# Summing the high and low parts of the expert gates inside PSUM, by two products of 128 columns

**Profiler page.** One profiled execution on the slowest core, in us unless ns is written; L12 is line 12 of the kernel. 1 busy time (PEld: TensorE's weight loads), 2 busy tenths in 40 slices (PEclk: granted clock), 3 DMA queues, 4 the chain that ended last, 5 costly groups with the idle time before them and its releaser, 6 DMA issues.

```text
span 4030.7 us, 67791 instructions
## 1 busy us (share of the span) xinstructions
PE 3966.3 (98%) x21108; PEld 3332.3 (83%) x21108; DVE 3283.2 (81%) x5720; ACT 2210.8 (55%) x3915; POOL 1106.1 (27%) x1021
## 2 busy tenths in 40 slices
PE   8999999999999999999999999999999999999998
PEld 8978899888888877777779899988888887777776
DVE  6467677985999877999879987688689997777776
ACT  5446544555666655555564465455556665555554
POOL 4100010000122266666620002000012225666662
PEclk9999999999999999999999999999999999999999
DMA  6534655676666688898875544666666668888885
GB/s 225 176 115 143 199 177 189 212 219 206 205 199 198 200 300 287 283 333 310 307 239 179 176 159 153 194 202 213 219 191 199 198 202 280 291 288 305 286 289 185
DMA packets 319525, 899.44 MB, mean 223 GB/s; under 512 B 38256, under 2 KB 105584, under 8 KB 316016
## 3 DMA queue, kind: packets, MB, share of 16 engines
q1 hardware_dynamic: 285728, 812.75, 62.0%
q0 software_dynamic: 28672, 67.27, 5.2%
q10 hardware_dynamic: 4944, 17.06, 1.2%
HBM read 846.61 MB, written 50.33 MB: 223 GB/s over the span
## 4 chain that ended last, share of the span: by engine, by line
PE 90%; DVE 6%; ACT 2%; DMA 1%; issue 1%; DVEq 0%; ACTq 0%; SPq 0%
PE psum L459 12%; PE psum L461 11%; PE psum L460 11%; PE psum L515 9%; PE psum L517 9%; PE psum L516 9%; PE psum L1838 5%; PE psum L1839 5%; PE psum L1840 5%; DVE sb_w_lo L2443 3%; PE psum L2030 2%; PE psum L2032 2%; PE psum L2031 2%; PE psum L450 2%; PE psum L525 1%; DMA sb_raw<-in_v 1%
## 5 line engine op out<-in xcount | busy, mean ns | idle before, releaser
L2119 ACT CAST sb_w_hi<-sb_raw 128x512 fp32r<-128x512 f32 x2736 | 1691.9, 622 | 1536.6 <-PE psum L517 503.8
L2443 DVE TENSOR_TENSOR sb_w_lo<-sb_raw,sb_w_hi 128x512 fp32r<-128x512 f32 x2736 | 1916.4, 733 | 668.5 <-ACT sb_w_hi L2119 660.7
L459 PE MATMUL psum<-sb_w_hi,sb_act_hl 128*128 128x512 f32 x2048 | 800.2, 391 | 5.2 <-DVE sb_w_lo L2443 4.9
L461 PE MATMUL psum<-sb_w_lo,sb_act_hl 128*128 128x512 f32 x2048 | 799.2, 390 | 0.0
L460 PE MATMUL psum<-sb_w_hi,sb_act_hl 128*128 128x512 f32 x2048 | 798.2, 390 | 0.0
L515 PE MATMUL psum<-sb_w_hi,sb_act_hl 128*128 128x512 f32 x1792 | 707.3, 395 | 10.0 <-DVE sb_w_lo L2443 8.4
L517 PE MATMUL psum<-sb_w_hi,sb_act_hl 128*128 128x512 f32 x1792 | 698.0, 390 | 0.0
L516 PE MATMUL psum<-sb_w_lo,sb_act_hl 128*128 128x512 f32 x1792 | 697.6, 389 | 0.0
L2376 POOL TENSOR_TENSOR sb_work<-sb_scratch,sb_work 128x512 f32 x128 | 173.3, 1354 | 1400.0 <-ACT sb_scratch L589 1400.0
L459 PEld LDWEIGHTS psum<-sb_w_hi,sb_act_hl 128*128 128x128 f32 x2048 | 384.8, 188 | 86.8 <-DVE sb_w_lo L2443 6.2
L1838 PE MATMUL psum<-sb_act_hl,sb_w_hi 128*128 128x256 f32 x1488 | 429.4, 289 | 26.5 <-DVE sb_w_lo L2443 13.8
(11 more groups left out here) (396 smaller groups left out, 4828.9 us busy)
## 6 DMA issues: line engine op xcount, KB each, us to landing
sb_raw<-in_u SPq DMA_DIRECT2D x512, 512.0 KB, 3.7
sb_raw<-in_v SPq DMA_DIRECT2D x512, 512.0 KB, 5.0
sb_raw<-in_w_z SPq DMA_DIRECT2D x82, 512.0 KB, 3.8
sb_raw<-in_w_gates SPq DMA_DIRECT2D x64, 512.0 KB, 3.6
acts_mid<-sb_up_acts SPq DMA_DIRECT2D x124, 256.0 KB, 5.0
sb_raw<-in_w_proj SPq DMA_DIRECT2D x56, 512.0 KB, 4.2
sb_raw<-in_w_q SPq DMA_DIRECT2D x48, 512.0 KB, 3.9
sb_raw<-in_w_branch SPq DMA_DIRECT2D x32, 512.0 KB, 4.1
```

The source lines that it names most:

```text
L459: pe.matmul(ps, h, w_hi[:, c, :], start=k == 0, stop=False)
L461: return pe.matmul(ps, h, w_lo[:, c, :], start=False, stop=k == 15)
L2119: act.copy(w_hi[:, c, :], raw[:, 2 * par + c // 2, (c % 2) * 512:(c % 2) * 512 + 512]).then_inc(hi_ready, 1)
L2443: dve.tensor_tensor(w_lo[:, c, :], raw[:, 2 * par + c // 2, (c % 2) * 512:(c % 2) * 512 + 512], w_hi[:, c, :].bitcast(F32), ALU.subtract). ...
```

**Starting point.**

- median time of three executions: 4036.17 us
- the profiled execution: 4032.52 us, its span 4030.7 us
- TensorE busy: 3966.3 us, 98% of the span
- VectorE busy: 3283.2 us, 81%
- ScalarE busy: 2210.8 us, 55%
- GpSimd busy: 1106.1 us, 27%
- chain that ended last: TensorE 90%, VectorE 6%, ScalarE 2%
- granted TensorE clock: 0.998 of full speed, over the span

**Computes.**

```python
def peer_ffn(h, w_q, sub_keys, u_emb, v_emb):        # block 1; block 2 has the same form
    def one_block(xb):
        ...
        top_s, pos = lax.top_k(cand_s, PEER_TOPK)                    # 16 of 256, for each of 8 heads
        expert = jnp.take_along_axis(cand_i, pos, axis=-1)           # i1 * 128 + i2
        g = jax.nn.softmax(top_s, axis=-1)
        u = u_emb[expert]
        a = jax.nn.gelu(jnp.einsum('thkd,td->thk', u, xb).astype(jnp.float32), approximate=False)
        coef = (g * a).astype(xb.dtype)
        return jnp.einsum('thk,thkd->td', coef, v_emb[expert])
    ...
```

**Modification.** The two parts of a group now go to the same 128 PSUM columns: for each token one product with the high part starts the sum and a second one with the low part is added to it. Both use the same stationary matrix `slot_hot`. ScalarE copies the sum once. The copy of the low half, its buffer, the additions on GpSimd and the semaphore `gate_out` are gone; a group uses one PSUM bank of its two.

```diff
@@ 
-        gate_low = scratch[:, 0:2, :].rearrange("p a b -> p (a b)").rearrange("p (n t) -> p n t", t=4)
@@ 
         def hot_bank(half):
 
-            return psum[:, 4 + 2 * half:6 + 2 * half, :].rearrange("p b (j q n) -> p (b j) q n", q=2, n=P)
+            return psum[:, 4 + 2 * half, :].rearrange("p (j n) -> p j n", n=P)
@@ 
                 for j in range(4):
-                    mm = pe.matmul(hot_bank(half)[:, j, :, :], slot_hot[:, 4 * half + j, :], gate_hot[:, 4 * half + j, :, :],
-                                   start=True, stop=True)
+                    for part in range(2):
+                        mm = pe.matmul(hot_bank(half)[:, j, :], slot_hot[:, 4 * half + j, :], gate_hot[:, 4 * half + j, part, :],
+                                       start=part == 0, stop=part == 1)
                 mm.then_inc(hot_used, 1)
@@ 
             def gather(g, half, _):
                 act.wait_ge(hot_used, g + (h0 + 1))
-                act.copy(gate_e[:, :, bass.ds(g * 4, 4)], hot_bank(half)[:, :, 0, :].rearrange("p t n -> p n t"))
-                if not isinstance(g, int) or g or blk == 2:
-                    act.wait_ge(gate_out, g + h0)
-                act.copy(gate_low, hot_bank(half)[:, :, 1, :].rearrange("p t n -> p n t")).then_inc(parts_out, 1)
+                act.copy(gate_e[:, :, bass.ds(g * 4, 4)], hot_bank(half).rearrange("p t n -> p n t")).then_inc(parts_out, 1)
@@ 
-            dve.wait_ge(gate_out, GROUPS * blk)
@@ 
-                def add_low(g, half):
-                    pool.wait_ge(parts_out, g + (GROUPS * blk + 1))
-                    e = gate_e[:, :, bass.ds(g * 4, 4)]
-                    pool.tensor_tensor(e, gate_low, e, ALU.add).then_inc(gate_out, 1)
-
-                tiles(pool, 0, GROUPS, add_low)
-                pool.wait_ge(gate_out, GROUPS * (blk + 1))
+                pool.wait_ge(parts_out, GROUPS * (blk + 1))
```

More of the change, by code:

```diff
@@ L315, in build_two_blocks @@
         slots_done, slots_ready = sem("slots_done"), sem("slots_ready")
-        hot_ready, hot_used, gate_out = sem("hot_ready"), sem("hot_used"), sem("gate_out")
+        hot_ready, hot_used = sem("hot_ready"), sem("hot_used")
         hot_equal, parts_out = sem("hot_equal"), sem("parts_out")
```

**Outcome.** New time over old: 1.0136, so slower.

The changed kernel takes 4087.97 us (median of four executions, 4087.77 to 4091.89), against 4034.89 us for the kernel before beside it: a ratio of 1.0136, 95% interval 1.0121 to 1.0151. That is 53 us slower. The time lies inside the predicted range of 4055 to 4240 us, near its lower end; the predicted 4211 us was 123 us too high.

A forecast was written before the change was run, and what follows sets the result against it. TensorE was taken to bound the kernel where the change acts; 128 groups at 1.37 us more each gave 175 us on top of about 4034 us, and 4211 us was predicted, range 4055 to 4240 us.

The forecast's parts named there:

- TensorE paces the stretch: Around the 128 groups TensorE's products follow each other without a gap, four products of 256 columns taking 0.47 us a group.
- the work removed is off the path: ScalarE's copy and GpSimd's addition only make slack; removing them gains at best a microsecond or so at block stage changes.
- the likeliest case: In each group, rounded 128-column products fall to the plain 32-bit rate: 1.37 us more, 175 us in all; chance 0.65.
- the middle case: Each 128-column product takes 0.117 us, bound by something like its weight load: 0.47 us more a group, 60 us; chance 0.2.

**Why the prediction was right on the side and wrong on the size.**

**The main cause of the outcome.** The change split each product of 256 columns into two of 128, and every product loads its 128 x 128 stationary matrix anew, even where the matrix is the same as the one before. In the traces a load begins no earlier than the product ahead of it. Such a load takes 0.111 us. Under 256 moving columns (0.117 us) it is hidden; under 128 (0.06 us) it is not, and the load sets the pace. Of the eight short products the first load is hidden under the large product ahead; the other seven, and that of the large product behind, follow each other: 8 x 0.111 = 0.89 us, then 0.23 us to the end of that large product's turn. By the records' starts this is the same 1.12 us: a group's products went from 0.47 to 0.84 us, and the large product behind them from 0.23 to 0.28 us. Together that is 0.42 us more for each of 128 groups, 54 us, against a measured 53 us (4034.89 to 4087.97 us). Halving the moving columns of the eight products did not bring the time down (4093.96 us); halving the stationary columns, which shortens each load, did (4045.11 us); and so did leaving out four of the eight products (4030.64 us).

**Right: TensorE paces the stretch, and the work removed is off the path.** The prediction gave the removed copy and addition at most a microsecond or so. With only these two taken away and the four products of 256 columns left, the kernel took 4033.17 us against 4032.61 us, a ratio of 1.0002 (0.9993 to 1.0012), so they were worth at most 3 us. This holds although VectorE had next to no idle time here before the change, and was given 1.1 us a group back.

**Wrong: the price of a product of 128 columns.** The step that failed is the likeliest case, at a chance of 0.65: that rounded products of 128 columns fall to the rate of plain 32-bit ones, 0.22 to 0.25 us each and 175 us in all. They take 0.105 us each in the mean, and stand as one record each, not two. Their 128 columns pass in 0.06 us, and with 64 columns in each of the eight products the kernel got no faster (4093.96 us), so the columns don't bound at all. The prediction took the step because no rounded product in the trace had fewer than 256 columns, and it filled the gap with the only other rate in sight; but the rows of plain products say nothing on rounded ones. Of the two figures, the rows give the 0.25 us (two records of 0.124 us); no row has the 0.22 us. The term was put at 1.37 us more a group and is 0.42 us, so 4211 us was forecast and 4088 us came.

**Undervalued: the middle case.** The prediction also named, at 0.2, a case in which something other than the columns, the weight load, bounds a product, at the 0.117 us of a 256-column one: 60 us in all. That was the mechanism. Its 0.47 us a group was made of 8 x 0.117 - 0.47; with the measured 0.111 us of a load it is 8 x 0.111 - 0.47 = 0.42 us. In the starts of the products this shows as 0.37 us more for the eight products and 0.05 us more for the large product behind, whose own load is only half hidden under the last short one. The kernel before bounded it already: a 256-column product every 0.117 us, each with a load, means that a load takes no more than 0.117 us.

**Right by its bounds only.** The range of 4055 to 4240 us held the time because it was made wide enough for both cases, and not because the favoured one was right; the chance of 0.88 for slower pointed to the right side.

**What to carry to other kernels.**

Where TensorE paces a stretch, count its products and their loads, not only their columns: here a product with a 128 x 128 stationary matrix of rounded 32-bit numbers cost at least its load of 0.11 us, so splitting one of 256 columns in two cost about 0.10 us (0.42 / 4), and dropping half the columns at the same number of products gave almost nothing. A sum in PSUM that saves a copy and an addition on other engines is a gain only where those engines end the wait. Before work is moved off an engine, look for idle time on the one that paces: if there is none, the rest of the profile can shrink (here GpSimd by 173 us, VectorE by 103 us) and the time stays.

**What the runs showed of the hardware that was not expected.**

- A second product with the same stationary matrix right behind the first was no cheaper: the changed kernel's 1024 products had 1024 loads, 0.111 us apart where they set the pace, and eight products took 0.84 us whether equal matrices stood next to each other or four products apart.
- The cost of short products reaches one product further. The 512-column product behind them took 0.28 us up to its successor behind a 128-column one and 0.32 us behind a 64-column one, against 0.23 us behind a 256-column one: the shorter the last product, the more of the next load lies open (0.05 and 0.08 us of its 0.111 us).
- Products of rounded 32-bit numbers keep their pace a column below 256 columns: where no load was in the way, a product's successor started 0.03 us behind 64 columns, 0.06 us behind 128 and 0.117 us behind 256. Eight of 128 columns with 64 stationary columns came every 0.060 us.
- GpSimd's addition held up a VectorE instruction for about 1.1 us (1.79 us in place of 0.68 us). It ran from 1199.65 to 1200.98 us, and VectorE's instruction, begun at 1199.75 us, ended 0.56 us after it. The Trainium skill, SBUF — State Buffer, section Who interferes with whom, says that a VectorE instruction with two inputs in SBUF contends with a GpSimd instruction that reads SBUF, and that the order of issue decides which of the two is blocked. The rows agree, as the instruction reads two tiles of SBUF, began after the addition and ended about one instruction's time after it.
